# Moving the memory norm of the first cross attention to an earlier place in the mixer

**Trace summary.** One profiled execution on the slowest core, in us unless ns is written; L12 is line 12 of the kernel. 1 busy time (PEld: TensorE's weight loads), 2 busy tenths in 40 slices (PEclk: granted clock), 3 DMA queues, 4 the chain that ended last, 5 costly groups with the idle time before them and its releaser, 6 DMA issues.

```text
span 2400.2 us, 33634 instructions
## 1 busy us (share of the span) xinstructions
PE 2345.3 (98%) x14448; PEld 2095.9 (87%) x14448; DVE 1793.2 (75%) x1835; ACT 1369.6 (57%) x1348; POOL 119.3 (5%) x94
## 2 busy tenths in 40 slices
PE   7999999999999999999999999998999999999999
PEld 7989999788888888888888888887889999888999
DVE  5856556766788888888888888885677676767666
ACT  5535445364577677767777777775445444644443
POOL 3001000001100000000000000000210001301000
PEclk9999999999999999999999999998999999999999
DMA  7644465463599999999999999994433555433553
GB/s 236 221 142 159 158 212 164 154 199 106 187 369 343 352 353 351 348 354 349 346 351 355 340 353 350 350 372 159 129 109 117 191 192 168 125 119 99 185 176 106
DMA packets 309692, 566.91 MB, mean 236 GB/s; under 512 B 12386, under 2 KB 137601, under 8 KB 309408
## 3 DMA queue, kind: packets, MB, share of 16 engines
q1 hardware_dynamic: 304752, 559.34, 67.0%
q10 hardware_dynamic: 4784, 5.35, 0.7%
HBM read 563.60 MB, written 1.05 MB: 235 GB/s over the span
## 4 chain that ended last, share of the span: by engine, by line
PE 82%; DVE 8%; DMA 5%; ACT 4%; issue 0%; POOL 0%; ACTq 0%; DVEq 0%; POOLq 0%
PE bank L1005 20%; PE bank L796 15%; PE bank L1023 9%; PE bank L645 9%; PE bank L780 7%; PE bank L633 6%; PE bank L248 5%; DVE wL L200 4%; DMA raw<-in_od_moe_gu 4%; ACT wH L229 3%; PE bank L655 2%; PE bank L1293 2%; PE bank L1345 2%; PE bank L621 1%; DVE arena L200 1%; DMA raw<-in_od_moe_down 1%
## 5 line engine op out<-in xcount | busy, mean ns | idle before, releaser
L200 DVE TENSOR_TENSOR wL<-raw,wH 128x2048 fp32r<-128x2048 f32 (+2 forms) x544 | 1209.6, 2231 | 359.1 <-ACT wH L229 356.1
L229 ACT ACTIVATE wH<-raw 128x2048 fp32r<-128x2048 f32 (+2 forms) x544 | 1014.6, 1867 | 504.0 <-PE bank L796 105.1
L1005 PE MATMUL bank<-wH,ra 128*128 128x512 f32 x1792 | 577.7, 393 | 1.9 <-DVE wL L200 1.3
L1005 PEld LDWEIGHTS bank<-wH,ra 128*128 128x128 f32 x1792 | 336.4, 188 | 74.2 <-DVE wL L200 2.6
L796 PE MATMUL bank<-ra,wH 128*128 128x256 f32 x2112 | 384.9, 284 | 5.4 <-DVE ra L203 5.4
L1005 PE MATMUL bank<-wL,ra 128*128 128x512 f32 x896 | 348.8, 389 | 0.0
L796 PEld LDWEIGHTS bank<-ra,wH 128*128 128x128 f32 x2112 | 330.6, 193 | 8.3 <-DVE ra L203 6.9
L796 PE MATMUL bank<-ra,wL 128*128 128x256 f32 x1056 | 299.3, 283 | 0.0
L1023 PE MATMUL bank<-wH,ra 128*128 128x512 f32 x896 | 288.2, 393 | 2.0 <-DVE ra L200 1.8
L645 PE MATMUL bank<-wH,ra 128*128 128x512 f32 (+2 forms) x800 | 225.2, 364 | 4.8 <-DVE ra L203 4.8
L796 PEld LDWEIGHTS bank<-ra,wL 128*128 128x128 f32 x1056 | 203.3, 193 | 0.0
(11 more groups left out here) (212 smaller groups left out, 2562.4 us busy)
## 6 DMA issues: line engine op xcount, KB each, us to landing
raw<-in_od_moe_gu SPq DMA_DIRECT2D x224, 1024.0 KB, 6.5
raw<-in_od_moe_down SPq DMA_DIRECT2D x112, 1024.0 KB, 6.7
raw<-in_ev_ffn_gu SPq DMA_DIRECT2D x22, 1024.0 KB, 5.1
raw<-in_ffn_w_gate SPq DMA_DIRECT2D x22, 1024.0 KB, 5.5
raw<-in_ffn_w_up SPq DMA_DIRECT2D x22, 1024.0 KB, 5.4
raw<-in_ffn_w_down SPq DMA_DIRECT2D x22, 1024.0 KB, 5.0
raw<-in_xa_wkv SPq DMA_DIRECT2D x16, 1024.0 KB, 5.4
raw<-in_od_pw_w SPq DMA_DIRECT2D x12, 1024.0 KB, 5.1
```

Source lines behind the costliest of these rows:

```text
L200: self.op.tensor_tensor(out, a, b, op).then_inc(*self.sig.up(name))
L229: self.op.activation(out, a, ACT.Copy, **kw).then_inc(*self.sig.up(name))
L1005: m = p.op.matmul(out[:, :], a, b, start=half == 0 and c == 0 and i == 0, stop=half == 1 and c == 3 and i == 2)
```

**Starting point.**

| what | value |
| --- | --- |
| median of 3 runs | 2394.59 us (2394.42 to 2401.98) |
| profiled execution, its own time | 2401.98 us |
| its span in the profile | 2400.2 us |
| TensorE matmul, busy share of the span | 98% |
| VectorE, ScalarE, GpSimd | 75%, 57%, 5% |
| mean granted TensorE clock | 0.991 |

**Task.**

```
h   = rms_norm(x, ev_norm_mix) @ ev_w_in      # column blocks z0, z4, z8, z12 of 512
a   = causal convolution of z8 * z0 with ev_conv_a, times z4
b   = pooled means of z12, through ev_pool_w, times ev_pool_scale
x   = x + concat(a, b) @ ev_w_out
m   = rms_norm(mem, xa_norm_mem[0])           # "mem0": depends on the input mem alone
k,v = m @ xa_wkv[0]                           # read after the mixer
x   = x + attention(rms_norm(x, xa_norm[0]) @ xa_wq[0], k, v) @ xa_wo[0]
```

**Modification.** The three parts of the memory norm that follow the squares move ahead in the lists of three engines, and one block copy of ScalarE moves back.

- TensorE averages the squares before the second z0 block, where it did so between the two z8 blocks.
- ScalarE makes the block copies asked for by `("z0", 0)` after the mix root and the memory squares, where they stood ahead of that root. It takes the memory root right after them, and copies the high halves of the normed memory before the block copies asked for by `("z8", 1)`, where it did so ahead of the w_out blocks.
- VectorE scales the normed memory and splits it before it scales the first z8 results, where it did so after the mixer's products.
- The separate `blocks(("w_out", 0))` of ScalarE and VectorE go; the helpers that follow them ask for the same block first.

```diff
         block("z12", 1)
         block("z0", 0)
         self.pe_total(p, "mix")
+        self.pe_stat(p, "mem0")
         block("z0", 1)
         block("z8", 0)
-        self.pe_stat(p, "mem0")
         block("z8", 1)
...
         self.act_blocks(a, ("z12", 1))
-        self.act_blocks(a, ("z0", 0))
         self.act_total(a, "mix")
...
             a.do(("mem0", "sq", j), self.sq[:, 2 * j:2 * j + 2, :], self.memT[:, 2 * j:2 * j + 2, :], ACT.Square)
+        self.act_blocks(a, ("z0", 0))
+        a.wait_ge(*self.pe.of(("mem0", "ss", 3)))
+        a.do(("mem0", "root"), self.inv_m[:, :], self.ps(("mem0", "var"))[:, 0:256], ACT.Sqrt, bias=self.epst[:, 0:1])
         self.act_blocks(a, ("z0", 1))
         self.act_blocks(a, ("z8", 0))
+        self.act_hi(a, "mem0", self.MEM, None)
         self.act_blocks(a, ("z8", 1))
-        a.wait_ge(*self.pe.of(("mem0", "ss", 3)))
-        a.do(("mem0", "root"), self.inv_m[:, :], self.ps(("mem0", "var"))[:, 0:256], ACT.Sqrt, bias=self.epst[:, 0:1])
         self.act_blocks(a, "pool")
...
         self.act_y(a, 1)
-        self.act_blocks(a, ("w_out", 0))
-        self.act_hi(a, "mem0", self.MEM, None)
         self.act_fm(a, ("w_out",), 4, 2, None)
...
         self.dve_blocks(v, ("z8", 0))
+        self.dve_norm(v, "mem0", self.memT, "xa_norm_mem", 0, self.inv_m, self.MEM)
         self.dve_scaled(v, ("z8",), (0, 1), z[:, 8:12, :])
...
             self.dve_y_lo(v, k)
-        self.dve_blocks(v, ("w_out", 0))
-        self.dve_norm(v, "mem0", self.memT, "xa_norm_mem", 0, self.inv_m, self.MEM)
         self.dve_res_fm(v, ("w_out",), 4, 2)
```

**Effect.** The edit cost 0.54% of the run time.

| what | before | changed |
| --- | --- | --- |
| median of 7 runs each | 2399.29 us (2394.42 to 2402.54) | 2413.31 us (2407.61 to 2418.68) |
| profiled execution, its own time and span | 2401.98, 2400.2 us | 2420.16, 2418.4 us |
| TensorE, VectorE, ScalarE, GpSimd busy | 98%, 75%, 57%, 5% | 97%, 74%, 57%, 5% |
| mean granted clock | 0.991 | 0.990 |

The ratio of the times is 1.0054, with a 95% interval of 1.0042 to 1.0067: slower by 10 to 16 us of 2399.29. The median of before is 4.7 us above the 2394.59 us of its first three runs, one of which, of 2401.98 us, is the profiled execution itself. There are further runs: 19 of the changed kernel, with a median of 2411.04 us (2405.27 to 2416.53), and 29 of the kernel before, with a median of 2400.09 us (2392.33 to 2406.10). These medians differ by 10.95 us.

The account below looks back on a forecast made before the run. Around the change three engines take turns, with VectorE holding most handovers. The terms 6.1 + 7.5 - 1.9 - 0.6 = 11.1 us, added to 2394.6 us, gave about 2406 us, range 2400 to 2411 (slower 0.84).

Parts of the forecast that it names:

- The late copy: Mixer, first cost: ScalarE's block copy starts near 37.2, not 28.90, so VectorE's reciprocal and scaled copies start about 6.1 us later.
- The norm: Mixer, second cost: VectorE's 7.5 us memory norm now stands ahead of the first z4 low half, and TensorE runs dry.
- a wait absorbs 1.9 us: VectorE's wait of 1.89 us before the third z8 copy is about all it can absorb of the norm.
- The way to be not slower: Norm fits wholly into VectorE's waits, TensorE loses about 4 of 6.1 us: 2398.6 us; same 0.12, faster 0.04.
- Given back at the last w_out block: TensorE's last w_out block started at 88.05 on a low half behind the norm; 0.6 us of that wait goes.
- TensorE's early average: TensorE runs the memory statistic in a gap it has anyway; no term in the sum.
- the sum's start: The time before the change, 2394.6 us, to which the forecast added 11.1 us.
- the width: Forecast range for the whole time, 2400 to 2411 us around 2406 us.

**Why the prediction was right in the mixer and wrong in the time.**

**The cause.** The change makes the mixer's stage 11.04 us longer (95.93 to 106.97 us, from the second z12 block to TensorE's average for the first cross attention), because two delays follow one another on VectorE: a block copy of ScalarE that comes late, and the memory norm. VectorE does its list in order, and 7.4 of the 9.8 us that TensorE waits in the changed kernel from 16 to 130 us end with VectorE. With the block copy alone put back, the stage is 6.07 us shorter; with the norm alone put back, 3.18 us shorter; with both put back it is 97.09 us, and the whole time is 1.0004 of before (0.9991 to 1.0017). VectorE stood idle for 12.34 us with the late copy's low half at the head of its list; the reciprocal behind it needed the root alone, which was there by 36.6, and started at 42.70. The Trainium skill, "TensorE: Matmul & The Clock Gate", in its section "Architectural detail: the array is 16× 32×32, not 1× 128×128", says that the queues of ScalarE and VectorE are strictly first in, first out. The trace agrees.

**The late copy: forecast to start the reciprocal of the token norm, and all behind it, 6.1 us later.** Right. The reciprocal started 7.42 us later (42.70, not 35.28), 1.34 us of which this execution had lost before the change acts (its second z12 block began that much later): 6.08 us. Putting the copy back gave 6.07 us.

**The norm: forecast to take 7.5 us on VectorE, of which a wait absorbs 1.9 us.** Right in size. It took 57.87 to 65.42, 7.55 us. The last low half of the mixer's product started 86.13 - 72.95 - 1.34 = 11.84 us later, so 6.08 + 7.55 - 11.84 = 1.79 us were absorbed. The wait of 1.89 us that was to absorb it is gone; it stood ahead of the fourth and last z8 copy, not of the third as the prediction has it. The way to be not slower that the prediction names, a norm that fits wholly into VectorE's waits, did not happen: they took in a quarter of it.

**Given back at the last w_out block, which no longer waits behind the norm: forecast 0.6 us.** About right: 11.84 - 11.04 = 0.80 us, of which 0.55 us is the wait that is gone.

**TensorE's early average: given no term, since it was to run in a gap.** That holds only with the rest of the change. Moved alone, with its root, it made the stage 1.16 us longer: it waits 2.42 us for the squares, where TensorE before did half of a z0 block and then waited 1.29 us. With the norm early too the 1.16 us is hidden behind VectorE: average, root and norm moved early without the late copy made the stage 4.97 us longer, which is what the terms for the norm alone come to (7.55 - 1.79 - 0.80 = 4.96 us).

**What was not in the forecast: the clock.** With the norm put back and the copy left late, TensorE's clock fell in a wait of 4.17 us, and the 144 matmuls behind it took 19.79 us, where they took 17.27 us at full clock with the copy put back as well. That 2.5 us lay on the chain there. In the changed kernel the clock fell too (0.79 from 42 to 50 us), but VectorE with the norm set the end, so the slow matmuls cost nothing. That is why taking back the norm returns only 3.18 us, less than the 4.96 us that it takes on VectorE's path: the fallen clock takes 2.5 us of this, and some 0.8 us come back because the average is made ahead of that wait. In the kernel before, the average stood among the matmuls of that stretch, which took 8.90 + 3.46 + 5.75 = 18.11 us:

```profile
37.54 8.90 PE bank L633 x72
46.45 3.46 PE bank L581 x16
49.90 5.75 PE bank L633 x48
```

**The step that failed: the sum's start, and the width.** The forecast added 11.1 us to 2394.6 us, the median of three runs. Over 29 further runs the kernel before has a median of 2400.09 us and spans 2392.33 to 2406.10 us, so the start was 5.5 us too low. The forecast range, 2400 to 2411 us, was narrower than that spread, and the measured 2413.31 us lies above it. From 2400.09 us the same 11.1 us gives 2411.2 us, and the 19 further runs of the changed kernel have a median of 2411.04 us. The increase itself was forecast rightly, each of its terms to within 0.2 us: the stage's 11.04 us makes 1.0046 of 2400.09 us, inside the measured 1.0042 to 1.0067. The forecast did not weigh the two effects on TensorE, 1.16 us of the early average and 2.5 us of the clock; that neither lies on the chain of the whole change is in part luck.

**What stays open.** The two medians of seven runs differ by 14.0 us, 3 us more than the stage explains. The medians of the further runs differ by 10.95 us, as the stage does, so the 3 us are not seen again and speak for the spread between executions. The two profiled executions differ by 18.2 us. Most of what exceeds the stage there lies in the mixture-of-experts stage, from its first gate matmul to the last start of its down matmuls: 1003.2 us before and 1011.5 us changed. But it took 1009.1 us with the copy put back (mixer's stage 4.97 us longer), 1002.4 us with the norm put back (7.86 us longer) and 1006.9 us with both back (1.16 us longer), so it does not follow the mixer's delay in these five executions. What makes it vary stays open.

**What to carry to other kernels.**

Work that is wanted late costs little where it stands behind what others wait for: the memory norm cost at most 0.8 us in its old place. Moved ahead on an engine that works in order, it is paid in full, less only the waits it falls into: 7.55 us less 1.79 us here. So before moving a piece, list for each engine what stands right behind its new place and who waits for that: here one copy moved behind a root and 2.2 us of squares cost 6 us, as the next engine's list had its low half ahead of a reciprocal. Start a forecast from the spread of the old times, not from a median of three, when the effect is of the spread's size, and compare a stage of the trace beside the whole times.

**What the runs showed of the hardware.**

TensorE waited the same 2.42 us for the squares in all four kernels that make the average early, but the 16 matmuls behind it took 5.41 us with the whole change and with the copy put back, and 3.72 us with the norm put back and with both put back. The granted clock from 36 to 42 us was 0.72 in the first two, and 0.98 and 1.00 in the others. So in one profile of each, a wait of that length was followed by a lower clock in two executions and not in the other two. After the wait of 4.17 us the granted clock was 0.50, the level of 1.2 GHz, for 5.12 us, and then 1.00. The kernel before has waits of at most 1.3 us there, and its granted clock stays at 1.00.
